# The feed-forward part of a hybrid decoder layer on eight cores: gate and up by Strassen's seven half-size products from the third pair of column tiles on

### Which function is being tuned?

```python
def decoder_layer(...):
    ...
    h = x + merged @ w_o
    hn = rms_norm(h, g_ffn)
    h = h + (jax.nn.silu(hn @ w_gate) * (hn @ w_up)) @ w_down
    return h, ...
...
    y_prompt = rms_norm(hp, g_final)
```

### What does the change do?

The first two pairs of column tiles are still computed as before. From the third pair (p = 2) to the 22nd, a pair of 256 columns of gate (u = 0) or of up (u = 1) is one "unit" v. Its weights (2048 x 256) and `hnT` (2048 x 1152) are cut in halves along both axes, and the four quarter results come from seven products of 1024 x 128 by 1024 x 576 (Strassen's scheme in Winograd's form), each 8 matmuls deep in two banks of 288 columns. Partial sums that two results share are copied from the banks by ScalarE midway (`snapshot`), VectorE adds the other products to the copies (`combine`), forms the sums of weight quarters for every unit (`weight_sums`, `last_sum`) and once the sums of activation quarters (`act_sum`, one of them written over a quarter of `hnT`). The product tiles become three rotating pair tiles, the feed-forward weights use four slots instead of six, the last down tile's right half and the final gain are loaded near the end into space that the sums held, and the last phase takes the row tiles in the order 5 to 8, 0 to 4. The diff, cut to its core:

```diff
--- before.py
+++ after.py
...
 NW = 6
 NJ = DFF // 512
+NPR = DFF // 256
+TH = TR // 2
+NH = TR // 4
 
 def _bucket_tables():
     dist = np.arange(0, 128)
...
-        guT = [at(KB(121) - i * 9216, [4, TR], BF16) for i in range(2)]
-        NSG = 4
-        sgl = [at(KB(130) + i * 2048, [512], F32) for i in range(NSG)]
-        yjunk = at(KB(138), [512], BF16)
-        ysum = at(KB(139), [9, 4], F32)
+        G0 = W0 + 2 * 8192
+        guP = [at(G0 + i * 4608, [2, TR], BF16) for i in range(3)]
+        NSG = 3
+        sgl = [at(G0 + 9216 + i * 2048, [512], F32) for i in range(NSG)]
+        tsum = [at(KB(112) + i * 9216, [8, TH], BF16) for i in range(3)]
+        ssum = [[at(KB(72) + i * 2048, [8, 128], BF16) for i in range(2)],
+                [at(0, [8, 128], BF16), at(KB(139) + 4608, [8, 128], BF16)]]
+        pairs_at = [2048 + i * 2304 for i in range(5)] + [KB(139), KB(139) + 2304]
+        cbuf = [at(o, [2, NH], F32) for o in pairs_at]
+        g_fin_bc = at(KB(112), [D], F32)
+        wd_x = at(KB(121), [4096], BF16)
+        statf = at(W0 + NW * 8192, [16], F32)
+        ysum = at(W0 + NW * 8192 + 64, [9, 4], F32)
...
+        def gu_chunk(p, c):
+            if p < 2 * NJ - 1:
+                return guP[p % 3][:, c, :]
+            return at(G0 + 13824, [TR], BF16) if c == 0 else at(pairs_at[0], [TR], BF16)
 
...
-        for j in range(NJ - 2):
-            PHASES += [("gu", j + 1), ("dn", j)]
-        PHASES += [("gu", NJ - 1), ("dn", NJ - 2), ("dn", NJ - 1)]
-        W_GU, W_DN = {}, {}
+        p_sp = sem("p_sp")
+        PHASES = [("cl", 0)]
+        for p in range(2, NPR):
+            PHASES.append(("pr", p))
+            if p % 2 == 0 and p < NPR - 2:
+                PHASES.append(("dn", p // 2 - 1))
...
+        n_dn = 0
         for kind, j in PHASES:
-            if kind == "gu":
-                W_GU[j] = len(loads)
-
-                loads += [(1, p_gu, (20 if n < 2 else 24) if j == 0 else (j * 2 + n // 2 + 1) * 12) for n in range(4)]
-            else:
+            if kind == "cl":
+                W_PR[0] = len(loads)
+                loads += [(1, p_gu, 20 if n < 2 else 24) for n in range(4)]
+            elif kind == "pr":
+                W_PR[j] = len(loads)
+                loads += [(1, p_sp, 7 * (2 * (j - 2) + u + 1)) for u in range(2)]
+            elif kind == "dn":
                 W_DN[j] = len(loads)
                 loads += [(1, p_dn, j * 36 + (n + 1) * 18) for n in range(2)]
-        landed = []
+            else:
+                W_DN[NJ - 2] = len(loads)
+                W_DN[NJ - 1] = len(loads) + 2
+                loads += [(1, p_dn, 36 * (NJ - 1))] * 3
+
...
-                    bank_read.append((v_gu, 12 * j + n + 1))
-                else:
-                    place(down_bank, v_dn, 36 * j + n + 1)
-        for n in range(36):
-            place(down_bank, v_dn, NT2 + n + 1)
+        FIN = [5, 6, 7, 8, 0, 1, 2, 3, 4]
+
+
+        wo_bank = [g % 8 for g in range(36)]
+        cl_bank = [(36 + g) % 8 for g in range(24)]
+        order = [4, 6, 0, 2]
+        unit_bank, down_bank = {}, []
+        for kind, j in PHASES[1:]:
+            if kind == "pr":
+                for u in range(2):
+                    x, y, z, w = order
+                    unit_bank[2 * (j - 2) + u] = (x, y, z)
+                    order = [w, y, z, x]
+            else:
...
+        def quarter(t, kh, h):
+            return t[:, kh * 8:(kh + 1) * 8, h * (t.shape[2] // 2):(h + 1) * (t.shape[2] // 2)]
+
...
+                e.dma_start(out=y_out[i * 128:(i + 1) * 128, :], in_=yt[n % 4]).then_inc(st_y[n % 4], 16)
...
+                elif kind == "dn":
                     for nh in range(2):
                         load(W_DN[j] + nh, w_d, j * 512, 4, nh * 1024, 1024)
+            for nh in range(2):
+                load(W_DN[NJ - 2] + nh, w_d, (NJ - 2) * 512, 4, nh * 1024, 1024)
+            load(W_DN[NJ - 1], w_d, (NJ - 1) * 512, 4, 0, 1024)
+
+            e.wait_ge(p_sp, 14 * (NPR - 2) - 4)
+            e.dma_start(out=wd_x.rearrange("p (k n) -> p k n", k=4),
+                        in_=w_d[(NJ - 1) * 512:NJ * 512, 1024:2048].rearrange("(k p) n -> p k n", p=128)).then_inc(ld_wdx, 16)
 
 
         @block.tensor
         def _(e):
             def wait_load(n):
-                e.wait_ge(w_in_sem[n % NW], landed[n])
+                e.wait_ge(w_in_sem[slot_of(n)], landed[n])
 
             def wk(n, nk):
-                return wslots[n % NW].rearrange("p (k n) -> p k n", k=nk)
+                return wslots[slot_of(n)].rearrange("p (k n) -> p k n", k=nk)
 
             def group(out, pairs):
...
+            def take(b, reader, count):
+                e.wait_ge(*free[b])
+                free[b] = (reader, count)
+                return bank(b)
 
...
+            def product(b0, wts, act, first):
+                for k in range(8):
+                    for h in range(2):
+                        ins = e.matmul(bank(b0 + h)[:, 0:NH], lhsT=wts[:, k, :], rhs=act[:, k, h * NH:(h + 1) * NH],
+                                       start=(first and k == 0), stop=(k == 7), skip_group_check=True)
+                ins.then_inc(p_sp, 1)
+
+            def unit(p, u):
+                v = 2 * (p - 2) + u
+                x, y, z = unit_bank[v]
+                w = wk(W_PR[p] + u, KC)
+                s1, s2 = ssum[v % 2]
+                t1, t2, t4 = tsum
+                wait_load(W_PR[p] + u)
+                x_read = (a_sl, 4 * (v // 2) + 4) if u == 0 else (v_pr, 4 * (v // 2) + 4)
+                for h in range(2):
+                    take(x + h, *x_read)
+                product(x, quarter(w, 0, 0), quarter(hnT, 0, 0), True)
+                for h in range(2):
+                    take(y + h, v_cc, 3 * v + 1)
+                product(y, quarter(w, 1, 0), quarter(hnT, 1, 0), True)
+
+                e.wait_ge(v_sm, 4 * v + 3)
+                e.wait_ge(v_ts, 2)
+                e.wait_ge(a_sn, 3 * v + 1)
+                product(x, s2, t2, False)
+                for h in range(2):
+                    take(z + h, v_cc, 3 * v + 3)
+                product(z, s1, t1, True)
+
+                e.wait_ge(v_ts, 4)
+                e.wait_ge(a_sn, 3 * v + 2)
+                product(x, quarter(w, 0, 1), quarter(hnT, 0, 1), False)
+
+                e.wait_ge(v_sm, 4 * v + 4)
+                e.wait_ge(a_sn, 3 * v + 3)
+                product(z, quarter(w, 1, 0), quarter(hnT, 1, 1), False)
+
+                e.wait_ge(v_cc, 3 * v + 2)
+                product(x, quarter(w, 1, 1), t4, False)
 
             def wd(j, nb):
-                w4 = wslots[(W_DN[j] + nb // 2) % NW].rearrange("p (k n) -> p k n", k=4)
+                if j == NJ - 1 and nb >= 2:
+                    w4 = wd_x.rearrange("p (k n) -> p k n", k=4)
+                else:
+                    w4 = wslots[slot_of(W_DN[j] + nb // 2)].rearrange("p (k n) -> p k n", k=4)
                 return [w4[:, k, nb % 2 * 512:(nb % 2 + 1) * 512] for k in range(4)]
 
             def rows(j, i):
-                return [guT[j % 2][:, k, i * 128:(i + 1) * 128] for k in range(4)]
-
-            for kind, j in PHASES[:-2]:
-                if kind == "gu":
-                    gate_up(j)
+                return [gu_chunk(2 * j + k // 2, k % 2)[:, i * 128:(i + 1) * 128] for k in range(4)]
...
+            for kind, j in PHASES[:-1]:
+                if kind == "cl":
+                    gate_up()
+                elif kind == "pr":
+                    unit(j, 0)
+                    unit(j, 1)
...
+            for n in range(3):
+                wait_load(W_DN[NJ - 2] + n)
+            for n in range(9):
+                i = FIN[n]
+
+                if n == 0:
+                    e.wait_ge(v_pr, 4 * (NPR - 2) - 1)
+                elif n == 4:
+                    e.wait_ge(v_pr, 4 * (NPR - 2))
                 for nb in range(4):
-                    group(next_bank(), list(zip(rows(NJ - 2, i) + rows(NJ - 1, i), wd(NJ - 2, nb) + wd(NJ - 1, nb)))).then_inc(p_dn, 1)
+                    if n == 0 and nb == 2:
+                        e.wait_ge(ld_wdx, 16)
+                    g = NT2 + 4 * n + nb
+                    group(take(down_bank[g], v_dn, g + 1),
+                          list(zip(rows(NJ - 2, i) + rows(NJ - 1, i), wd(NJ - 2, nb) + wd(NJ - 1, nb)))).then_inc(p_dn, 1)
...
+            def snapshot(v, n):
+                b0 = unit_bank[v][2 if n == 2 else 0]
+                dst = cbuf[(v % 2) * 4 + n]
+                e.wait_ge(p_sp, 7 * v + (1, 3, 4)[n])
+                if v >= 2:
+
+                    e.wait_ge(v_pr, 4 * (v // 2 - 1) + (1, 3, 2)[n])
+                e.activation(out=dst, in_=psum[:, b0:b0 + 2, 0:NH], func=AF.Identity).then_inc(a_sn, 1)
+
+            def silu(v, n):
+                b = cbuf[(0, 2, 1, 3)[n]]
+                if n < 3:
+                    e.wait_ge(v_cc, 3 * v + n + 1)
+                    e.activation(out=b, in_=b, func=AF.Silu).then_inc(a_sl, 1)
+                else:
+                    x = unit_bank[v][0]
```

(196 more changed lines are left out.)

83 lines of the change are left out of this document (41 added, 42 removed).

### What does the profiler show before the change?

How to read it: one execution, slowest core, us unless ns; L and a number is a source line. 1 busy time by engine, 2 the same in 40 slices (tenths; PEclk the granted TensorE clock), 3 DMA queues, 4 the chain that set the end, 5 groups by cost and what they waited for, 6 DMA issues and landing times.

```text
span 1936.3 us, 30082 instructions; the slowest of 8 cores (1931.7 to 1936.3 us)
## 1 busy us (share of the span) xinstructions
PE 1901.4 (98%) x11682; PEld 985.5 (51%) x11682; DVE 725.2 (37%) x1404; ACT 365.9 (19%) x868; POOL 177.2 (9%) x201
## 2 busy tenths in 40 slices
PE   6999999999999999999999999999999999999997
PEld 4755565545555555444554545454545454444443
DVE  5456788522222222143115151514242333324236
ACT  4465555411111111221000000000000000000023
POOL 1222220100001110000000000000000000100000
PEclk8999999999999999999999999999999999999999
DMA  8994662836666595939497474636555564738324
GB/s 296 167 162 44 68 74 35 86 49 66 66 66 66 66 115 91 251 48 155 65 115 88 44 87 44 88 44 87 53 79 55 77 61 71 74 58 88 57 74 152
DMA packets 227140, 170.99 MB, mean 88 GB/s; under 512 B 34277, under 2 KB 211127, under 8 KB 222969
## 3 DMA queue, kind: packets, MB, share of 16 engines
q0 software_dynamic: 196320, 121.65, 54.3%
q1 hardware_dynamic: 30650, 47.41, 9.0%
q10 hardware_dynamic: 32, 0.02, 0.0%
HBM read 275.85 MB, written 14.06 MB: 150 GB/s over the span
## 4 chain that ended last, share of the span: by engine, by line
PE 91%; DMA 6%; DVE 1%; SPq 1%; issue 1%; ACT 1%; DVEq 0%; ACTq 0%; POOLq 0%
PE psum L569 77%; PE psum L665 11%; DMA arena<-arena 2%; DMA arena<-w_o 2%; DMA arena<-x_ext 1%; PE psum L750 1%; PE psum L722 1%; PE psum L739 1%; SPq L431 1%; PE psum L638 0%; DVE arena L1417 0%; ACT arena L1040 0%; DVE arena L1187 0%; DVE arena L1480 0%; ACT arena L940 0%
## 5 line engine op out<-in xcount | busy, mean ns | idle before, releaser
L569 PE MATMUL psum<-arena 128*128 128x512 bf16 (+3 forms) x9552 | 1603.8, 331 | 4.0 <-DMA arena<-w_o 3.2
L569 PEld LDWEIGHTS psum<-arena 128*128 128x128 bf16 x9552 | 822.9, 98 | 782.3 <-issue 7.1
L1447 DVE TENSOR_TENSOR arena<-arena,psum 128x512 bf16<-128x512 f32 (+1 forms) x132 | 73.1, 554 | 586.0 <-PE psum L569 586.0
L1455 DVE TENSOR_TENSOR arena<-arena,psum 128x512 f32<-128x512 f32 x360 | 246.7, 688 | 74.6 <-PE psum L569 74.0
L665 PE MATMUL psum<-arena 128*128 128x512 bf16 x1024 | 237.5, 378 | 0.0
L1112 ACT ACTIVATE arena<-psum 128x512 f32<-128x512 f32 (+1 forms) x132 | 64.8, 491 | 895.0 <-PE psum L569 895.0
L665 PEld LDWEIGHTS psum<-arena 128*128 128x128 bf16 x1024 | 95.1, 97 | 98.1
L1389 DVE TENSOR_TENSOR arena<-arena,psum 128x512 f32<-128x512 f32 (+1 forms) x48 | 26.6, 554 | 252.5 <-PE psum L569 252.5
L1085 ACT ACTIVATE arena<-psum 128x512 f32<-128x512 f32 (+1 forms) x96 | 47.1, 491 | 322.0 <-PE psum L569 322.0
L458 POOL DMA_DIRECT2D arena<-w_g x22 | 25.2, 1148 | 699.5 <-PE psum L569 699.5
L458 POOL DMA_DIRECT2D arena<-w_in x36 | 37.3, 1041 | 490.5 <-PE psum L569 310.5
(11 more groups left out here) (138 smaller groups left out, 664.4 us busy)
## 6 DMA issues: line engine op xcount, KB each, us to landing
arena<-w_g POOLq DMA_DIRECT2D x22, 1024.0 KB, 16.8
arena<-w_u POOLq DMA_DIRECT2D x22, 1024.0 KB, 21.8
arena<-w_d POOLq DMA_DIRECT2D x22, 1024.0 KB, 12.6
arena<-w_in POOLq DMA_DIRECT2D x20, 1024.0 KB, 21.2
arena<-x_ext SPq DMA_DIRECT2D x19, 1024.0 KB, 19.9
arena<-w_in POOLq DMA_DIRECT2D x16, 768.0 KB, 13.9
arena<-w_o POOLq DMA_DIRECT2D x8, 1024.0 KB, 36.2
y<-arena SPq DMA_DIRECT2D x8, 1024.0 KB, 3.9
```

The costliest lines, as they stand in the source:

```text
L569: ins = e.matmul(out, lhsT=l, rhs=r, start=(k == 0), stop=(k == last))
L1447: e.tensor_tensor(out=guT[j % 2][:, mi, r0:r0 + w], in0=sgl[it % NSG][:, 0:w], in1=bank((gate_bank[it] + 1) % 8)[:, 0:w], op=ALU.mult).the ...
L1455: e.tensor_tensor(out=hs, in0=hs, in1=bank(down_bank[g]), op=ALU.add).then_inc(v_dn, 1)
```

### How fast was the old version?

| | before |
|---|---|
| measured time, median of 3 (lowest to highest) | 1942.42 us (1941.11 to 2161.49) |
| span of the profiled execution, core 0 | 1936.3 us (the cores: 1931.7 to 1936.3) |
| mean granted TensorE clock, core 0 | 0.994 |
| TensorE matmul busy | 1901.4 us, 98% |
| VectorE busy | 725.2 us, 37% |
| ScalarE busy | 365.9 us, 19% |
| GpSimd busy | 177.2 us, 9% |
| chain that ended last, by line | the matmuls of `group` (L569) 77%, L665 11% |
| chain from 999.87 us on | 925.63 us without a break on L569, x5190 |

### What was expected?

The prediction took TensorE to bound the kernel where the change acts. Its terms, -69 us for the units, +6 at the entry and +5 near the end, gave -58 us, or 1884 us, with a range of 1868 to 1912.

### Faster or slower?

The kernel now needs 3.0% less time.

| | before | after |
|---|---|---|
| measured time, median (lowest to highest) | 1941.76 us (1940.22 to 2161.49) | 1882.13 us (1881.52 to 1991.05) |
| ratio, 95% interval | | 0.9696 (0.9683 to 0.971) |
| span of the profiled execution, slowest core | 1936.3 us (core 0) | 1881.0 us (core 3) |
| the cores | 1931.7 to 1936.3 us | 1865.4 to 1881.0 us |
| mean granted clock, by core | 0.994 to 0.998 | 0.991 to 0.994 |

The kernel is 3.0% faster. The highest times of both kernels are of runs in which the cores of one die had a lower clock; ratios leave such runs out, here and in the experiments.

A forecast was written before the change was run, and what follows sets the result against it.

The forecast's parts named there:

- The bound: Where the change acts, TensorE is busy without a break from 1000 to 1900 us at full clock; all other engines wait.
- The gain of a unit: Gate and up on TensorE: a unit falls from 15.87 to 14.1 us, 1.74 us from each of 40, 69 us.
- The prices: TensorE's matmul times in gate and up: 0.2175 us for 512 columns, 0.0609 for 128, 0.126 for 288.
- The sums on VectorE: Weight sums of 1024 columns in each unit: 1.22 us each, or 0.69 if bf16 runs as in the copy.
- the narrowest wait: Seventh product waits for second combine: VectorE has 6.4 us of work, TensorE 6 us and 2 us more; just fits.
- at most 8.7 us: VectorE's work in each unit of gate or up, beside 14.1 us of TensorE.
- The step that failed: the weights: Weight slots, counted in phases: 28 us or more from release to use, against 13 to 22 us to land.
- the activation sums: At the entry, three of 4608 columns, up to 4.9 us each, pile up: 1 to 11 us of idle TensorE.
- the late loads at the end: Near the end the half tile and the final gain are loaded late: some 5 us.

### Why was the prediction right, and which of its terms were not?

The main cause of the measured outcome is that each of the 40 units (256 columns of gate or of up over all rows) needs 112 matmuls of 288 columns, 13.72 us, where it needed 15.60 us of matmuls before. TensorE bounds this part, without a break but for one of 1.0 us on two cores, so the 75 us come off the time; one wait for a weight tile at the entry, of up to 14.6 us, and the lower clock behind it give about 16 back, and the kernel went from 1941.76 to 1882.13 us. On a chip where the changed kernel takes 1879.3 us by its ratio, computing an eighth product in each unit took it to 1958.1 us, 78.8 us more, and leaving an eighth of the gate and up matmuls of the same ten blocks out of the kernel before took 77.2 us off it.

- **The bound.** The forecast said that TensorE sets the pace and that all other engines wait for it. It held: with 2.4 us more of VectorE work for each unit the time was 1878.60 and 1880.67 us, the same as the 1879.3 us without it.
- **The gain of a unit.** The forecast was 1.74 us a unit, 69 us in all, and it was 1.88 us and 75 us. The prices were a little high because they were made by dividing a form's busy time by its count. The forms' busy times overlap where one follows on the other (838.8 + 74.1 = 912.9 us in a stretch of 900 us). By the spacing in the timeline, 512 columns take 6.91/32 = 0.216 us, 128 take (15.60 - 2 x 6.91)/32 = 0.056 us, and 288 take 0.1225 us, all at a granted clock of 1.00. The Trainium skill, on the page "TensorE: Matmul & The Clock Gate", section "Wait — 56ns, not 53.3ns?", gives N/2.4 + about 2.5 ns from start to start of back-to-back matmuls at the full clock; by an estimate from it 288 columns would take 122.5 ns. The trace agrees with its 0.1225 us.
- **The sums on VectorE.** The forecast left open whether the bf16 sums take 1.22 or 0.69 us. They take 0.686 us for 1024 columns and 2.55 us for 4608, so 0.52 ns a column, half of the 1.04 ns a column of the f32 operations before the change. The Trainium skill, page "VectorE: DVE Perf Modes", section "Mode 2×_1P — pack two bf16 into one 32-bit read", says that an addition of two 16-bit tensors gives two results a cycle, and the page's section "Specifications" gives a clock of 0.96 GHz; by an estimate from both a column takes 0.52 ns, and the trace agrees. The forecast held that the narrowest wait, that of the seventh product for VectorE's second addition to a partial sum (the second combine), "just fits"; with the lower price VectorE was idle for 2.05 us ahead of that addition. The forecast's "at most 8.7 us" of VectorE a unit is the mean of a unit of gate and one of up at the higher price: all four gated products fall into the unit of up, which comes to 7 x 0.75 + 4 x 1.22 = 10.1 us at that price and to 8.0 us at the measured ones.
- **The step that failed: the weights.** The forecast counted 28 us or more between the release of a weight slot and its next use. Behind the first two units and ahead of the last phase that gave no wait: there neither TensorE nor VectorE waited for a weight load on any core. It is not so at the entry: the first two pairs of column tiles, computed as before, fill all four slots. They take every column tile for one stretch of rows before the next stretch, and so release no slot before group 20 of 24, about 3 us ahead of the need, while the load took 17.0 us on the slowest core. The kernel before had two further slots there. TensorE's wait was 14.6 us on two cores and 6.6 to 12.7 us on the others; on two of the others the next tile was late too, held VectorE for 4.6 us and TensorE for 1.0 us more. With two tiles released halfway the wait was gone and the time was 1866.01 us, 13.3 us less than the 1879.3 us without that edit.
- **The entry and the end otherwise.** The forecast gave 6 us to the activation sums and 5 us to the late loads at the end. Both were near zero. The sums were finished before the load landed, and with two tiles released halfway, where the load came in time and the groups had another order, VectorE held TensorE for 0.8 us only. At the end TensorE of the slowest core ran from 1808.90 us to its last matmul without a break; VectorE waited 4.2 us for the final gain, and the banks covered it. On core 5 TensorE waited 0.5 us for the late half tile, and on no other core.

So the forecast of 1884 us came out 2 us from the measurement partly by luck: a gain 6 us larger and 11 us of entry and exit that did not come stood against 16 us of a wait and its clock that the forecast did not have.

### What carries over to other kernels?

Where TensorE is busy without a break, take the price of a matmul from start to start and not from busy time over count, and then a scheme with fewer products gives its full share, if the sums run beside it on an engine that is idle half of the time. When a change gives up buffers of a prefetch ring, count the distance from release to need at the transition into the repeated phases and not only inside them: here the ring was wide enough in the repeated phases and too narrow at their first tiles. A loop order that holds every buffer to its end is the first thing to change there.

### What did the runs show of the hardware that was not expected?

- The same 1 MB weight tiles landed sooner after the change, though the same bytes were moved by the same queue. By each core's median the tiles of up took 19.0 to 21.9 us before and 9.2 to 10.8 us after, on all eight cores. Those of gate took 13.9 to 17.4 us before on six cores and 9.2 to 9.9 us after on the same six; on cores 5 and 6, with 9.5 and 9.3 us before, they did not land sooner (10.7 and 9.6 us). Fewer slots allow fewer loads at a time; that this is the reason was not tested.
- The wait at the entry costs more than its length. Behind 14.6 us of idle time the granted clock was 0.73 over 7 us, and 1.75 us were lost; with the tiles released halfway, where TensorE was idle for 0.8 us, it was 1.00. The loss does not follow the length of the wait: on core 7 a wait of 8.7 us was followed by two units of 30.39 us, 2.95 us over 27.44.
- Each pair of matmuls in `product` uses the same weights and the trace still has a weight load for each (4480 for 4480). At 288 columns that is hidden: a load takes 98 ns and the matmuls follow at 122.5 ns.
